# Dummy matmuls taken out, semaphore raises moved late and a normalisation moved early in a two-block transformer kernel

### What does this kernel compute?

```python
def first_block(x, ...):
    h = rms_norm(x, mix_pre_norm)
    proj = h @ w_in                      # attention + retention, then w_out
    x = x + rms_norm(mixed, mix_post_norm)
    h = rms_norm(x, ffn_pre_norm)
    u = causal_depthwise_conv(h @ w_up, conv_w, conv_b)       # width 3
    y = gelu(u_gate) * u_val
    return x + rms_norm(y @ w_down, ffn_post_norm)

def gated_mixer(h, ...):                 # second block
    proj = h @ w_in                      # 5120 columns
    out_a = diff_attention(qa, ka, va, lam, ...)   # ends: o = rms_norm_2(o, subln_w) * (1 - lam_init)
    out_b = chunk_band_attention(qb, kb, vb, rel_bias)
    gates = sigmoid(proj[..., o0:] + b_gate)
    return (gates[0] * (out_a @ w_branch_a) + gates[1] * (out_b @ w_branch_b)) @ w_out
# then: layer_norm, and 32 experts, top 4 of them for each token
```

### What does the change do?

It takes out two of the calls of `keep_busy` and one of the five matmuls of the third, raises the loop's semaphores on VectorE after the splits of the first tile pairs and not at the program's start, and has ScalarE's root done after chunk 22 (in chunk 24 before) and `diff_out` after the softmax of pair 9 (after that of pair 11 before).

```diff
--- before.py
+++ after.py
@@ -451,7 +451,6 @@
                                                    h[:, t, P * k:P * (k + 1)], ident)
                         if k % 2 and t == T - 1:
                             last.then_inc(s["hT_ps"], 1)
-                keep_busy(1, 7)
                 pe.wait_ge(s["hT_act"], 4)
                 pe.wait_ge(s["hT_dve"], 4)
 
@@ -552,11 +551,6 @@
                 if lo <= j < hi:
                     scores(j)
 
-
-            def keep_busy(n, bank):
-
-                for _ in range(n):
-                    mm(ps[:, bank, :], ident, stay[:, 0:512], start=True, stop=True)
 
             pe.wait_ge(s["tab_stay_in"], 16)
             pe.wait_ge(s["cols_in"], 16 * 8)
@@ -652,10 +646,14 @@
                 for n in range(2):
                     mixed(n, t, 4, KD).then_inc(s["mixed_ps"], 1)
 
+            def keep_busy(n, bank):
+
+                for _ in range(n):
+                    mm(ps[:, bank, :], ident, stay[:, 0:512], start=True, stop=True)
+
             turn_tile(0, 0)
-            keep_busy(5, 6)
+            keep_busy(4, 6)
             turn_tile(0, 1)
-            keep_busy(1, 2)
             def three(out, hi, lo, x_hi, x_lo, start, stop):
 
                 mm(out, hi, x_hi, start=start, stop=False)
@@ -1330,8 +1328,6 @@
                 high(p + 3)
                 if n >= 18:
                     values(n - 14)
-                if n == 24:
-                    root(stat[:, 32:40], P, 1)
                 if n not in BY_ROWS:
                     act.wait_ge(s["m2_step"], p + 2)
                     copy(0, ps[:, bank, :]).then_inc(s["proj_act"], 1)
@@ -1365,6 +1361,8 @@
             chunk(20, plain(lambda i: m2["vb"][:, i, :]))
             for g in range(4):
                 chunk(21 + g, gates(g))
+                if g == 1:
+                    root(stat[:, 32:40], P, 1)
             turned(11)
             copied(15, m2["oaT"].rearrange("p a b -> p (a b)"), both(0))
             values(11)
@@ -1596,10 +1594,6 @@
                     softmax(j)
 
 
-            for u in range(2):
-                dve.sem_inc(s[f"conv{u}"], 1)
-                dve.sem_inc(s[f"y{u}"], 1)
-                dve.sem_inc(s[f"y{u}_lo"], 1)
             dve.wait_ge(s["x1_in"], 16)
             given(v.scalar_tensor_tensor(h[:, 1, :], x[:, 1, :], 1.0, x[:, 1, :], ALU.mult, ALU.mult, accum_out=stat[:, 1:2]))
             for t in range(T):
@@ -1701,6 +1695,10 @@
             tile_low(1, range(4, KD), [5, 6])
 
 
+            for u in range(2):
+                dve.sem_inc(s[f"conv{u}"], 1)
+                dve.sem_inc(s[f"y{u}"], 1)
+                dve.sem_inc(s[f"y{u}_lo"], 1)
             fchain = ctx.enter_context(nc.semaphore("first_tap"))
 
             def low_down(k):
@@ -1798,7 +1796,8 @@
             link(v.memset(m2["toep"][0:64, :, 192:SEQ], NEG))
             for j in range(4, 14):
                 attend(j, 4, 12)
-            diff_out()
+                if j == 9:
+                    diff_out()
             for m in range(KD):
                 dve.wait_ge(s["gates_ready"], 2 if m < 4 else 4)
                 dve.wait_ge(s["branch_ps"], m + 1)
```

### What did one profiled run look like?

How to read it: one execution, slowest core, us unless ns; L and a number is a source line. 1 busy time by engine, 2 the same in 40 slices (tenths; PEclk the granted TensorE clock), 3 DMA queues, 4 the chain that set the end, 5 groups by cost and what they waited for, 6 DMA issues and landing times.

```text
span 1508.4 us, 25047 instructions
## 1 busy us (share of the span) xinstructions
PE 1345.2 (89%) x9248; PEld 795.3 (53%) x9249; DVE 428.0 (28%) x885; ACT 339.8 (23%) x663; POOL 122.5 (8%) x58
## 2 busy tenths in 40 slices
PE   7999999998999998988998888988889988889865
PEld 6454999887999753443344343343334433333432
DVE  1326677755542281111111111111111111111112
ACT  1235666545666020100010010010000001000101
POOL 0000122005764000000000000000000000000000
PEclk9999999999999999999999999999999999999997
DMA  9441466855434378999999999999999999999996
GB/s 342 156 125 56 122 191 181 313 195 189 147 140 161 101 315 349 428 427 423 427 403 429 424 428 427 424 428 426 427 425 427 424 425 425 429 426 424 413 428 257
DMA packets 113492, 494.34 MB, mean 328 GB/s; under 512 B 7617, under 2 KB 55089, under 8 KB 80465
## 3 DMA queue, kind: packets, MB, share of 16 engines
q1 hardware_dynamic: 111971, 491.50, 81.2%
q10 hardware_dynamic: 1486, 2.34, 0.5%
HBM read 492.76 MB, written 1.06 MB: 327 GB/s over the span
## 4 chain that ended last, share of the span: by engine, by line
PE 61%; DMA 33%; ACT 2%; issue 2%; DVE 2%; SPq 0%; DVEq 0%; ACTq 0%
DMA big_mem<-in_w_exp_in 29%; PE ps L895 15%; PE ps L936 6%; PE ps L661 5%; PE ps L662 5%; PE ps L663 5%; PE ps L489 4%; PE ps L878 4%; DMA big_mem<-in_w_exp_out 3%; PE ps L805 2%; PE ps L633 2%; PE ps L814 2%; PE ps L685 1%; PE ps L687 1%; PE ps L686 1%
## 5 line engine op out<-in xcount | busy, mean ns | idle before, releaser
L895 PE MATMUL ps<-big_mem,ring_mem 128*32 128x512 f32 (+1 forms) x2304 | 378.3, 633 | 69.8 <-DMA big_mem<-in_w_exp_in 69.8
L895 PEld LDWEIGHTS ps<-big_mem,ring_mem 128*32 128x32 f32 (+1 forms) x2304 | 111.6, 124 | 312.6 <-issue 197.8
L936 PE MATMUL ps<-big_mem,x 128*32 128x256 f32 (+1 forms) x1888 | 181.7, 430 | 8.3 <-DMA big_mem<-in_w_exp_out 4.4
L661 PE MATMUL ps<-hT_hi,w_hi 128*128 128x256 f32 x600 | 171.1, 285 | 1.3 <-DVE hT_lo L1503 1.3
L878 PEld LDWEIGHTS ps<-ring_mem,h 128*128 128x128 f32 x1056 | 137.9, 201 | 62.3 <-issue 61.1
L663 PE MATMUL ps<-hT_hi,w_lo 128*128 128x256 f32 x600 | 169.8, 283 | 0.0
L662 PE MATMUL ps<-hT_lo,w_hi 128*128 128x256 f32 x600 | 169.8, 283 | 0.0
L878 PE MATMUL ps<-ring_mem,h 128*128 128x96 f32 x1056 | 155.3, 292 | 0.8 <-DVE ring_mem L1871 0.8
L1912 DVE TENSOR_SCALAR ring_mem<-ps 128x256 f32<-128x256 f32 (+1 forms) x36 | 18.7, 520 | 432.3 <-PE ps L895 432.3
L1408 ACT ACTIVATE ring_mem<-ring_mem 128x256 f32<-128x256 f32 (+1 forms) x36 | 17.7, 493 | 489.9 <-DVE ring_mem L1912 489.9
L936 PEld LDWEIGHTS ps<-big_mem,x 128*32 128x32 f32 (+1 forms) x1888 | 70.7, 115 | 105.6 <-issue 64.7
(11 more groups left out here) (302 smaller groups left out, 1350.0 us busy)
## 6 DMA issues: line engine op xcount, KB each, us to landing
big_mem<-in_w_exp_in SPq DMA_DIRECT2D x128, 2048.0 KB, 22.9
big_mem<-in_w_exp_out SPq DMA_DIRECT2D x128, 1024.0 KB, 22.6
ring_mem<-in_w_in SPq DMA_DIRECT2D x15, 2048.0 KB, 8.1
ring_mem<-in_w_up SPq DMA_DIRECT2D x44, 512.0 KB, 5.0
ring_mem<-in_w_down SPq DMA_DIRECT2D x5, 2048.0 KB, 8.8
ring_mem<-in_w_out SPq DMA_DIRECT2D x4, 2048.0 KB, 8.5
ring_mem<-in_w_branch_a SPq DMA_DIRECT2D x1, 2048.0 KB, 7.4
ring_mem<-in_w_branch_b SPq DMA_DIRECT2D x1, 2048.0 KB, 7.3
```

The source lines that it names most:

```text
L661: mm(out, hi, x_hi, start=start, stop=False)
L895: last = mm(out, stationary, weights[:, f, w * q:w * (q + 1)] if m > XS else weights[:, :, w * q:w * (q + 1)], start=start, stop=stop)
L936: last = mm(ps[m * q:m * (q + 1), 4 + at // XS, 0:w], aT[:, k % n, k // n, :], wout[:, k, w * q:w * (q + 1)], start=(k == 0), stop=(k == K ...
```

### How fast was the old version?

| | |
|---|---|
| time, median of 3 runs | 1510.87 us (1510.29 to 1511.11) |
| the profiled execution's own time | 1510.29 us |
| its span | 1508.4 us |
| granted TensorE clock, mean | 0.978 |
| TensorE matmuls busy | 1345.2 us (89%) |
| VectorE busy | 428.0 us (28%) |
| ScalarE busy | 339.8 us (23%) |
| chain that ended last | PE 61%, DMA 33%, ACT 2%, issue 2%, DVE 2% |

### Faster or slower?

The edit cost 0.51% of the run time.

| | before | after |
|---|---|---|
| time, median of 8 runs each | 1511.18 us (1509.34 to 1513.77) | 1518.77 us (1514.29 to 1522.42) |
| ratio to before, 95% interval | | 1.0051 [1.0034, 1.0067] |
| the profiled execution's own time | 1510.29 us | 1517.68 us |
| its span | 1508.4 us | 1515.8 us |
| granted TensorE clock, mean | 0.978 | 0.976 |

What follows compares the result with a forecast made beforehand. TensorE was taken to set the end, nearly always busy up to about 515 us, with delays passing through; 1.7 + 4 + 5 (2.5 per clock fall) = 10.7 us, giving 1521.5 us, range 1514 to 1525.

Steps and rivals of the forecast that it cites:

- the two places: Start of the up-projection and the mixer of the second block: each becomes an idle TensorE stretch of about 4 us.
- the condition that it gave for the fall of the clock: At both places: idle stretches of about 4 us, since the granted clock fell after one of 4.6 us.
- First term: Start of the up-projection: the loop can't start before about 153.45, so 1.66 us of matmuls move behind the wait; 1.7 us.
- strongest way to the other side: Both places: splits hide the mixer's delay, late conv0 costs only TensorE's existing wait; time stays 1511 us; same 0.06.
- Second term: Start of the up-projection: work at a lowered clock after the idle stretch costs 2.5 us.
- Third term: Second block's mixer: root and scalings ahead of pair 10's exponentials, some 5.6 us against 1.8 us margin; stall about 4 us.
- Fourth term: Second block's mixer: work at a lowered clock after the stall costs 2.5 us.
- No gain on the other side: Where the early scalings' result is used: it was not awaited, so nothing is won there.

### Why was the prediction right, and where its terms were off?

**The outcome.** Forecast were 1521.5 us and a range of 1514 to 1525, against 1511 before; measured were 1518.77 us, a ratio of 1.0051 [1.0034, 1.0067], or 7.7 us. Direction and range held, and so did the two places. The sum of 10.7 us was 3 us too high, because three of its four terms were, and the condition that it gave for the fall of the clock, an idle stretch of some 4 us, was met in neither place.

**The main cause.** Two separate losses on TensorE's chain. With the root and the eight scalings moved early and nothing else changed, the kernel was slower by 1.0021 [1.0006, 1.0036]; with the dummies out and the raises late, by 1.0023 [1.0011, 1.0034]: 3.2 and 3.4 us, together 6.6 of 7.7. In the trace of the changed kernel the mixer's chunks 23 and 24 took 4.05 us longer and the start of the up-projection 2.98, and the delay passed unchanged through what follows: the stretch from chunk 24 to the first gather of the experts took 70.18 us in both traces. In each place a wait of TensorE (2.31 and 2.71 us) stands beside matmuls at 1.2 GHz. How the 3.4 us divide between the up-projection and the program's start, where a dummy is gone too, the times don't show.

**First term, the late raise: 1.7 us were forecast, 0.35 found in the trace with the raises alone late.** By time that kernel was 1.1 us slower, with an interval from -0.5 to 2.6. The loop of the up-projection on TensorE starts when VectorE has raised a semaphore. The prediction had it start only when VectorE was done with its last splits (subtractions for the low parts), near 153.45. In the changed kernel it started at 152.61, while these splits ran until 153.65. The raise went out right behind VectorE's last wait among those splits, for a rounding on ScalarE that ended at 152.49, and did not wait for the operations issued ahead of it. And the part of the first step that moved behind that point had a wait of 0.83 us in its middle, which vanished. So for this place the prediction's own strongest way to the other side, that the late raise costs only what TensorE waited there anyway, came near the truth.

**Second term, the clock at the start of the up-projection: 2.5 us forecast, and some 1.5 to 2.6 found.** The stretch from the first turned tile to the first ScalarE step of the up-projection was 1.82 us longer in the trace with only dummies and raises changed and 2.98 in that of the whole change; without the raise's 0.35 the difference, 1.5 and 2.6, is left to the clock. It fell to 1.2 GHz at 151.8 in the changed kernel, 4.1 us after the last dummy and 1.9 us after the last turned tile. So the size held, but not the reason. The prediction put the fall down to the length of the idle stretch, some 4 us from the turned tile to the late start of the loop, by a price read behind an idle stretch of 4.6 us. The stretch was 2.71 us. With all dummies and the raises late it was 1.85 us, and the clock stayed at 2.4 GHz; with the dummies out and the raises early it was only 1.31 us, and the clock fell, at 152.7, but the half speed was spent in part inside the wait for the splits, and the first ScalarE step came only 0.61 us later. The clock fell here in all three traces without these dummies and in none of the five with them. So in these traces the fall goes with the missing dummies and not with the length of the wait, and the late raise puts more work under it. That the term came out near its forecast is luck in part: taking the dummies out returned nothing, as forecast, but the forecast did not see that they held the clock.

**Third term, the stall in the mixer: 4 us forecast, 2.31 measured.** The chain was as described: root, eight scalings, softmax of attention pair 10, its exponentials, then rounding and subtraction of piece 35, the last piece of weights of the mixer's projection chunk 23. Off was its length. The prediction added the reload of the exponential table, 1.28 us, behind the softmax; ScalarE loaded it at 462.47, while it waited for VectorE until 466.83, so it cost nothing. Without it the forecast of 5.6 us less a margin of 1.8 comes to 2.5. The traces bear that out: against the last copy of chunk 22 the exponentials began 4.13 us later (8.47 us behind it, against 4.34), and in the kernel before TensorE began piece 35 at 466.36, 1.67 us after its split was done. The Trainium skill, "ScalarE: Activation LUTs", section "What ACT_TABLE_LOAD costs", gives a load of 1283 ns and a drain of about 1380 ns for a switch; the load agrees (1.28 us), the drain is not to be seen here: the load of 460.16 ends at 461.44 and the root behind it starts at 461.45.

**Fourth term, the clock behind the stall: 2.5 us forecast, 1.4 measured.** With two dummies in the wait, and the normalisation early as in the change, the clock stayed at 1.00 and 1.36 us came back of the 3.93 that the early normalisation cost there. Half speed lasted 3.4 us, from 472.7 to 476.1, and not the 6.9 that had served as the price. What sets that length stays open: at the start of the up-projection the same wait of 2.71 us came with 6.8 us of half speed in the changed kernel and with 3.4 in that with dummies and raises alone. The Trainium skill, "TensorE: Matmul & The Clock Gate", section "HAM oscillation — how this bites in real kernels", tells of waits between bursts of matmuls that send the engine to half rate, so that the next burst starts slow; this trace agrees in part, with a wait of 2.31 us ahead of the fall, but the burst began at full speed, at 472.22, and slowed down at 472.7.

**What the prediction left out.** The dummy at the program's start was valued at nothing. The 64 matmul passes of the first projection took 14.05 us in all four traces with it; in the four without it they took 14.05, 15.57, 15.74 and 16.77, in part at half speed. But with this dummy alone out the median was unchanged, 1.0000 [0.9991, 1.0009]. Whether it adds to the whole change is open; the changed kernel's own trace is the one with 14.05 us.

**No gain on the other side.** With the scalings done early nothing ended sooner, as forecast: the last copy of chunk 24 was followed by the same 70.18 us.

### What carries over to other kernels?

A matmul whose result nobody reads can be worth its place in a wait: judge it by the granted clock of the stretch behind it, with and without it, and not by whether the engine was waiting anyway. Work moved earlier on an engine off the chain delays what stands behind it in that engine's order; before moving it, follow that order to the next thing the chain waits for and compare the margin there (1.7 us here) with what is pushed in front. When adding up such a push, leave out what the engine does inside a wait that the push itself made longer.

### What did the runs show of the hardware that was not expected?

- A semaphore raise that stands by itself on VectorE went out before the operations ahead of it had ended: TensorE, waiting for it, began at 152.61, 1.04 us before the last of these operations ended at 153.65. It came 0.12 us behind the end, at 152.49, of the ScalarE operation that VectorE's last wait was for. The two other traces with the raises late have the same distances within 0.01 us. That the wait and nothing else set the moment was not tested.
- The length of TensorE's wait did not tell whether the clock would fall: ahead of the up-projection it fell with a wait of 1.31 us (dummies out) and held with one of 1.85 us (dummies in, raises late).
- The clock may fall after the wait, with work under way: at 472.7 for a wait that ended at 472.22 in the changed kernel, at 152.7 for one that ended at 152.17 with only the dummies out, and at 14.5 for one that ended at 13.57 without the dummy at the start.
- Where falls lie differs between traces, in stretches that no edit touched too: the fall near 350 us was missing in two of eight, which made the stretch from the up-projection to chunk 22 about 1.4 us shorter (295.3 against 296.7). The time of one kernel goes with its mean granted clock: the changed kernel's eight runs took from 1514.29 us, with a mean granted clock of 0.978, to 1522.42 us, with 0.970. So a few microseconds between two single traces need not come from the edit.
